# Two-layer encoder trunk with routed experts: one-hot products for two late experts, earlier combinations, powers ahead of gathers

## The chip, the core and the metric

The kernel is written for one core of a Trainium2 chip. TensorE (PE) multiplies matrices and transposes, VectorE (DVE), ScalarE (ACT) and GpSimd (POOL) do the elementwise work, and SyncE (SP), ACT and POOL issue the DMAs. Operands are float32. The metric is the device time of one execution in microseconds (us); it is lower for a faster kernel.

## The reference

768 tokens (256 of one request, 512 of another, 6 tiles of 128 rows) of width 1024 pass through two layers. Each layer adds a mixer of four branches and then a mixture of experts; a last RMSNorm gives the output. What matters here is the second half of a layer and the norms:

```
def rms_norm(x, g):
    y = x * rsqrt(mean(x * x, axis=-1) + 1e-6)
    return y * g

x = x + hybrid_mixer(rms_norm(x, norm_mix_g[l]), ...)
x = x + hierarchical_moe(rms_norm(x, norm_ffn_g[l]), ...)

# hierarchical_moe: best of 4 groups, then the best 2 of its 4 experts, with weights combine[s, e]
a = h @ w1[e]; b = h @ w3[e]                # 1024 -> 256
hid = silu(a) * b * combine[..., e]
y = sum over e of hid @ w2[e]               # 256 -> 1024
```

## The kernel before

The program is written per engine, and the engines meet only in semaphores. Nothing is scheduled by a planner around the change: the order of the code in each engine's function is the order of its queue. A layer runs through a head, a mixer and a tail. `x` holds the 6 tiles in SBUF.

**Head** (`head_sync`, `head_tensor`, `head_scalar`, `head_vector`, `head_gpsimd`). For each tile ACT squares the rows (`head_square`, L767), DVE takes the mean (`variance`, L856), POOL raises it to the power -0.5 (`power`, L967), DVE scales the rows into `hb` (`scale`, L874), PE transposes them (`turn`, L701) and ACT evicts them to `hT` (`evict`, L778). PE then projects tiles 0 and 3 directly (`tile`, L733, `project` evicts) and tiles 1-2 and 4-5 in pairs with seven products of half size (`pair`, L750), for which DVE forms sums of weights (`weights_sum`, L881) and of rows (`rows_sum`, L890). In layer 0 PE begins with filler matmuls (`keep_busy`, L707), and ACT copies the gain row from PSUM (L797).

**Tail** (`tail`). Tokens are scattered by expert into `blocks` in DRAM. The 16 experts are run in the order `ORDER`: eleven, then a loop over expert 14 and spare blocks (position `LOOP` = 11), then four late ones at positions 12 to 15 (`END` = 15). For each, PE transposes the rows (`turn_in`, L2175), multiplies up (L2183) and down (L2218), DVE forms the hidden rows (`hidden`, L2579 and L2583), and DVE and ACT evict half of the result each to `y_sb` (`rows_out`, L2588 and L2304); ACT stores it. Up to the loop the rows return to `blocks`; the four late results go to `late_dram`, 128 rows each (L2311).

When the loop is over POOL gathers for each tile the rows of its two experts (`gather`, L632) and DVE adds them with their weights (`combine`, L639). A row that went to a late expert has weight 0 there. It comes with a second gather: `late_slots` holds for each token its row in `late_dram` (or a row of zeros), POOL gathers it (`gather_late`, L648) and DVE adds it with `w_late` (`add_late`, L852). `split_late` (from L2562) computes both on DVE. The late gathers are the first thing that POOL does in the head of the next layer, or of the final norm: they wait for all four stores and all combinations.

Between layers all engines add to `layer_over`; SP waits for four, clears the semaphores of the layer and sets `cleared` (L2650), for which DVE, ACT and PE wait. ACT's load of the next layer's first weights into `ring` (L2357, 2 MB) runs meanwhile. After layer 1 the same head code runs once more with `layer == L`: only late additions, norm and the stores of the output.

## Time and profile before

| | us |
|---|---|
| median of 3 runs | 1969.98 (1969.86 to 1970.6) |
| the profiled execution | 1970.06 |
| its span | 1968.1 |
| PE busy | 1900.9 |
| DVE busy | 1134.0 |
| ACT busy | 477.6 |
| POOL busy | 400.8 |

The profile shows one execution. A group of instructions carries the line of the code, the engine, what it writes and reads, the count, and in brackets how long its engine sat idle before it and what ended that. PE records a float32 matmul as two passes, so a count there is twice that of the code for matmuls and the same for transposes. Layer 0 ends near 970 us, layer 1 near 1940.

### The profile page before, as it was taken

To read this page: it belongs to the slowest core of one execution; us is meant where nothing else is said; L and a number is where in the kernel's file an instruction comes from. 1 tells how busy PE (TensorE), PEld (TensorE's weight loads), DVE (VectorE), ACT (ScalarE), POOL (GpSimd) and SP (SyncE) were. 2 spreads that over 40 slices of the span, in tenths; PEclk is the share of its full clock that TensorE was granted. 3 is DMA by queue.
4 is the path that set the end of the run, shared out by engine and by line. 5 is a ranking of instruction groups with operands and counts; after the bars stand their busy time and mean duration, and the time that the engine had idled before them with its cause. 6 is when DMAs were issued, how large, how long until landed. Compare 5 with 4: busy or idle time off the path is not lost.

```text
span 1968.1 us, 25261 instructions
## 1 busy us (share of the span) xinstructions
PE 1900.9 (97%) x9038; PEld 1255.4 (64%) x9038; DVE 1134.0 (58%) x2171; ACT 477.6 (24%) x1048; POOL 400.8 (20%) x310
## 2 busy tenths in 40 slices
PE   9999999999999999999699999999999999999993
PEld 5655658756665546888465556586566655468882
DVE  4788732644786865111657886436457788641116
ACT  3133313343220011111132333132432300111112
POOL 2322233122220012000324222421222200210014
PEclk9999999999999999999899999999999999999997
DMA  4555677422328315999832111122223392179996
GB/s 179 207 200 203 229 277 269 176 95 84 128 94 323 149 41 212 405 404 368 329 108 115 75 75 75 43 86 81 86 86 118 127 347 91 70 273 423 384 372 240
DMA packets 77915, 376.32 MB, mean 191 GB/s; under 512 B 6705, under 2 KB 15281, under 8 KB 64578
## 3 DMA queue, kind: packets, MB, share of 16 engines
q1 hardware_dynamic: 43154, 260.35, 34.3%
q10 hardware_dynamic: 26000, 82.90, 11.0%
q0 software_dynamic: 8640, 31.46, 4.2%
q8 instruction: 75, 1.23, 0.3%
q14 instruction: 46, 0.38, 0.1%
HBM read 262.44 MB, written 113.30 MB: 191 GB/s over the span
## 4 chain that ended last, share of the span: by engine, by line
PE 87%; DVE 5%; DMA 5%; POOL 1%; issue 1%; ACT 1%; ACTq 0%; DVEq 0%; SPq 0%; POOLq 0%
PE bank L1038 41%; PE bank L2183 9%; PE bank L2043 8%; PE bank L2068 5%; PE bank L2218 4%; PE bank L1051 3%; PE bank L1064 2%; PE bank L1091 2%; PE bank L1129 2%; PE bank L750 2%; PE bank L1103 1%; DMA blocks<-ring,slots 1%; DMA gbuf<-blocks,slots 1%; PE bank L2175 1%; PE bank L1228 1%
## 5 line engine op out<-in xcount | busy, mean ns | idle before, releaser
L1038 PE MATMUL bank<-x,ring 128*128 128x384 f32 x1056 | 359.4, 489 | 2.3 <-issue 2.3
L1038 PE MATMUL bank<-hT,ring 128*128 128x384 f32 x1056 | 359.1, 489 | 0.1
L1038 PEld LDWEIGHTS bank<-x,ring 128*128 128x128 f32 x1056 | 195.4, 190 | 135.7 <-issue 12.5
L1038 PEld LDWEIGHTS bank<-hT,ring 128*128 128x128 f32 x1056 | 195.7, 190 | 134.6 <-issue 11.3
L1533 DVE SCALAR_TENSOR_TENSOR reg_a<-cvx,pp,reg_a 128x783 f32<-128x783 f32 x120 | 142.7, 1189 | 4.3
L1292 ACT ACTIVATE sums<-bank 128x384 f32<-128x384 f32 x132 | 64.9, 491 | 242.7 <-PE bank L1038 239.4
L2579 DVE SCALAR_TENSOR_TENSOR prob<-prob,bank 128x256 f32<-128x256 f32 x30 | 12.6, 421 | 179.0 <-ACT prob L2298 178.9
L1476 DVE SCALAR_TENSOR_TENSOR gbuf<-bank,sums 128x384 f32<-128x384 f32 x96 | 53.5, 557 | 86.5 <-PE bank L1038 78.6
L1813 POOL TENSOR_TENSOR ring<-dg,ring 128x512 f32<-128x512 f32 x24 | 34.1, 1421 | 257.0 <-PE bank L1038 257.0
L2266 ACT ACTIVATE prob<-x 128x1024 f32<-128x1024 f32 x12 | 12.7, 1057 | 291.7 <-DVE x L2431 291.7
L2043 PE MATMUL bank<-oT,wide 128*128 128x384 f32 x256 | 82.9, 486 | 0.0
L2043 PE MATMUL bank<-oT,reg_a 128*128 128x384 f32 x256 | 82.9, 486 | 0.0
L1787 POOL TENSOR_TENSOR ring<-ring 128x512 f32<-128x512 f32 x44 | 60.7, 1379 | 99.4 <-PE bank L1038 76.9
L1813 POOL TENSOR_TENSOR ring<-cvx,ring 128x512 f32<-128x512 f32 x20 | 25.5, 1273 | 241.4 <-PE bank L1038 241.4
L1306 ACT ACTIVATE gbuf<-gbuf,small 128x384 f32<-128x384 f32 x96 | 59.1, 615 | 56.1 <-DVE gbuf L1476 48.8
L2375 POOL TENSOR_TENSOR small<-small 128x1 f32<-128x1 f32 x12 | 6.8, 564 | 315.1 <-DVE small L2436 315.1
L2043 PEld LDWEIGHTS bank<-oT,reg_a 128*128 128x128 f32 x256 | 48.6, 190 | 33.9
L2043 PEld LDWEIGHTS bank<-oT,wide 128*128 128x128 f32 x256 | 48.6, 190 | 33.9
L1038 PE MATMUL bank<-x,dg 128*128 128x384 f32 x192 | 65.9, 486 | 0.0
L2068 PE MATMUL bank<-hT,oT 128*128 128x512 f32 x144 | 65.7, 595 | 0.0
L632 POOL DMA_INDIRECT ring<-blocks,slots x4 | 3.8, 962 | 302.4 <-SPq L2029 301.8
L1341 ACT ACTIVATE probT<-bank 128x256 f32<-128x256 f32 (+2 forms) x96 | 42.9, 447 | 92.2 <-PE bank L1103 89.2
(389 smaller groups left out, 3285.3 us busy)
## 6 DMA issues: line engine op xcount, KB each, us to landing
ring<-in_wd SPq DMA_DIRECT2D x26, 2048.0 KB, 9.6
blocks<-hT SPq DMA_DIRECT2D x16, 3072.0 KB, 22.3
gate_dram<-gbuf ACTq DMA_DIRECT2D x64, 384.0 KB, 2.3
ring<-gate_dram SPq DMA_DIRECT2D x16, 1536.0 KB, 7.3
ring<-in_we SPq DMA_DIRECT2D x8, 2048.0 KB, 14.8
hT<-blocks ACTq DMA_DIRECT2D x26, 512.0 KB, 9.7
wide<-in_we SPq DMA_DIRECT2D x6, 2048.0 KB, 24.8
oT<-in_we SPq DMA_DIRECT2D x6, 2048.0 KB, 22.8
```

What stands on the lines that cost most here:

```text
L1038: mm = nc.tensor.matmul(bank[i % 2][:, 0:HALF], w[:, k, :], a[:, k, :], start=(k == 0 and r in (0, 1, 3)), stop=(k == 3), skip_group_check ...
L1051: mm = nc.tensor.matmul(bank[i % 2][:, 0:BW], a[:, k, p * P:(p + 1) * P], w[:, k, :], start=(k == 0 and r in (0, 1, 3)), stop=(k == 3), sk ...
L1292: out(activate(sums[:, r // 2 if r < 3 else 0, :], b, ACT.Copy, scale=scale), i)
L1306: done(activate(c, c, ACT.Tanh, scale=0.5, bias=half(n)), cv_tanh if name == "cv" else None)
L1476: ins = stt(to, b, scale, held_rows, ALU.mult, ALU.add)
L1533: done(stt(y, src, w, y, ALU.mult, ALU.add), last)
L1787: done(tensor_(b12, b12, b11, ALU.subtract), t_done)
L1813: done(tensor_(b11, t2_of(name, g), b11, ALU.subtract), t_done)
L2043: mm = nc.tensor.matmul(branch_bank(q)[:, 0:HALF], wb_sb[m // 4][:, n, k, (m % 4) * P:(m % 4 + 1) * P], oT[:, 2 * n + k, half[hf]], start= ...
L2068: mm = nc.tensor.matmul(bank[out_bank[r]][:, :], a[:, k, p * P:(p + 1) * P], w[:, k, :], start=(k == 0 and r not in (2, 5)), stop=(k == 3) ...
L2183: mm = nc.tensor.matmul(bank[s][:, j * P:(j + 1) * P], up_w[slot][:, k, j * P:(j + 1) * P], xT[s][:, k, :], start=(k == 0), stop=(k == KD ...
L2218: mm = nc.tensor.matmul(y_bank(b)[c][:, :], hidT[s][:, k, :], down_w[slot][:, k, c * 512:(c + 1) * 512], start=(k == 0), stop=(k == 1))
```

## The change

- The last two late experts (positions 14 and 15) reach tiles 0 and 1 without a gather. `split_late` also forms, for each of the two tiles and experts, a 128x128 one-hot matrix times `w_late` (`at_end`); PE transposes the four (before the down product of position 14), ACT copies them to `sums`, and after the last expert PE multiplies them with `y_sb` (`end_product`) and DVE adds the result from PSUM (`add_end`). For rows of those experts `late_slots` of tiles 0 and 1 points to the row of zeros.
- The late gathers of tiles 0 and 1 then need only the first two late stores; they are issued at the end of the tail, into other places. DVE adds tile 0's before the last eviction and tile 1's after the border.
- DVE's combinations of tiles 3, 4 and 5 move ahead.
- In the next head POOL does the first power before the late gathers of tiles 2 and 3, the second before those of 4 and 5; DVE's weight sums, late additions and ACT's squares are put in another order.
- In layer 0 two of four fillers are left out, and ACT squares tile 1 before it copies the gain.
- `lsig_ln` and `ctanh_done`, `cz_done` and `cn_done`, `consts_done` and `params_in` are merged; two zero fills of `late_dram` are added at the start of layer 0.

DVE at the end of layer 0's tail and the start of layer 1's head; L639 and L645 are the combinations, L2588 and L2668 the evictions of positions 14 and 15, L852 and L871 late additions. Before:

```order
L639 SCALAR_TENSOR_TENSOR x<-wide,small,x 128x1024 x2
L2588 COPY hT<-bank 128x512
L639 SCALAR_TENSOR_TENSOR x<-wide,small,x 128x1024 x2
L2588 COPY hT<-bank 128x512
L639 SCALAR_TENSOR_TENSOR x<-cvx,small,x 128x1024
L639 SCALAR_TENSOR_TENSOR x<-gbuf,small,x 128x1024
L881 TENSOR_TENSOR wide<-ring 128x1024
L881 TENSOR_TENSOR wide<-ring,wide 128x1024
L881 TENSOR_TENSOR wide<-wide,ring 128x1024
L881 TENSOR_TENSOR wide<-ring,wide 128x1024
L852 SCALAR_TENSOR_TENSOR x<-reg_b,small,x 128x1024
```

and in the changed kernel:

```order
L645 SCALAR_TENSOR_TENSOR x<-wide,small,x 128x1024 x4
L2659 SCALAR_TENSOR_TENSOR prob<-prob,bank 128x256
L2663 TENSOR_TENSOR prob<-bank,prob 128x256
L645 SCALAR_TENSOR_TENSOR x<-cvx,small,x 128x1024
L645 SCALAR_TENSOR_TENSOR x<-gbuf,small,x 128x1024
L2668 COPY hT<-bank 128x512
L2709 SCALAR_TENSOR_TENSOR x<-dg,small,x 128x1024
L2668 COPY hT<-bank 128x512
L871 SCALAR_TENSOR_TENSOR x<-reg_a,small,x 128x1024
L878 TENSOR_TENSOR x<-bank,x 128x512 x2
```

The combination of tile 5 (`cvx`, `gbuf`) and a late addition now stand ahead of the two evictions, and the four sums of weights no longer come first in the head.

ACT at the start of layer 0; L767 and L778 are the squares, L797 and L812 the copies of the gain, L778 and L792 (`hT<-bank`) the evictions. Before:

```order
L767 ACTIVATE prob,small<-x 128x1024
L797 ACTIVATE probT<-bank 128x512 x2
L778 ACTIVATE hT<-bank 128x4x128 x2
L767 ACTIVATE prob,small<-x 128x1024 x2
L778 ACTIVATE hT<-bank 128x4x128 x2
```

and in the changed kernel:

```order
L778 ACTIVATE prob,small<-x 128x1024 x2
L812 ACTIVATE probT<-bank 128x512 x2
L792 ACTIVATE hT<-bank 128x4x128 x2
L778 ACTIVATE prob,small<-x 128x1024
L792 ACTIVATE hT<-bank 128x4x128 x2
```

The square of tile 1 moved ahead of the copies and of the first eviction.

The core of the diff (layer 0's order of DVE's sums, the merged semaphores and the zero fills are left out):

```
-                for n in range(4):
+                for n in range(2):
                     keep_busy(BW)
...
 def gather_late(pool, layer, t):
-            if t == 0:
-                pool.wait_ge(late_out, 16 * LATE * layer)
+            if t < BY_PRODUCT:
+                pool.wait_ge(late_out[0], 16 * (2 * layer - 1))
+                pool.wait_ge(combined, TOP * (T * (layer - 1) + 3))
+            else:
+                pool.wait_ge(late_out[0], 32 * layer)
+                pool.wait_ge(end_out, 16 * layer)
                 pool.wait_ge(combined, TOP * T * layer)
+            pool.wait_ge(late_out[1], 16 * layer)
...
 def evict(t):
                 act.wait_ge(ht_mm, t + 1)
+                if layer and t == 0:
+                    act.wait_ge(end_out, 16 * layer)
+                    act.wait_ge(late_out[0], 32 * layer)
...
             head_square(act, layer, 0)
             if layer == 0:
+                head_square(act, layer, 1)
                 act.wait_ge(h_done, 1)
...
             head_square(act, layer, 3)
-            head_square(act, layer, 4)
+            if layer == 0:
+                head_square(act, layer, 4)
             for r in (0, 2, 3):
                 pair(1, r)
             evict(3)
             pair(1, 6)
+            if layer:
+                head_square(act, layer, 4)
...
+            def add_end(t):
+                dve.wait_ge(end_mm, BY_PRODUCT * (layer - 1) + t + 1)
+                for c in range(2):
+                    xs = x[:, t, c * 512:(c + 1) * 512]
+                    done(tt(xs, end_bank[t][c][:, :], xs, ALU.add), x_new if c else None)
...
+            if layer:
+                add_late(1)
+                add_end(0)
+                variance(0)
+                scale(0)
+                add_end(1)
...
             if layer:
-                for n in range(4):
-                    weights_sum(n)
-                add_late(0)
-                variance(0)
-                scale(0)
-                add_late(1)
+                variance(1)
                 add_late(2)
+                scale(1)
+                norm(2)
+                weights_sum(0)
+                weights_sum(1)
...
             rows_sum(1, 0)
             rows_sum(1, 1)
+            if layer:
+                add_late(3)
             pair(1, 1)
...
-            for t in range(T - 1):
-                gather_late(pool, layer, t)
             pool.wait_ge(cleared, layer)
             pool.sem_inc(entered, 1)
             power(0)
-            gather_late(pool, layer, T - 1)
-            for t in range(1, T):
+            gather_late(pool, layer, 2)
+            gather_late(pool, layer, 3)
+            power(1)
+            gather_late(pool, layer, 4)
+            gather_late(pool, layer, 5)
+            for t in range(2, T):
                 power(t)
...
+                def end_product(t, n):
+                    for c in range(2):
+                        mm = nc.tensor.matmul(end_bank[t][c][:, :], end_rows[t][n], y_sb[n][:, c * 512:(c + 1) * 512],
+                                              start=n == 0, stop=n == 1)
+                    return mm
...
+                end_product(0, 0)
+                pe.wait_ge(y_ev, pos(END) + 1)
+                pe.wait_ge(y_ev_act, pos(END) + 1)
+                pe.sem_inc(layer_over, 1)
+                end_product(0, 1).then_inc(end_mm, 1)
+                end_product(1, 0)
+                end_product(1, 1).then_inc(end_mm, 1)
...
                 for b in range(LOOP + 1, NE):
+                    if b == LOOP + 3:
+                        combine(dve, layer, 3)
+                        combine(dve, layer, 4)
                     if b + 1 < NE:
                         hidden(b + 1)
...
+                    elif b == LOOP + 3:
+                        combine(dve, layer, 5)
+                    else:
+                        dve.wait_ge(gathered[0], 16 * (TOP + 1) * (layer + 1))
+                        done(stt(x[:, 0, :], y_late(0), w_late[:, 0:1], x[:, 0, :], ALU.mult, ALU.add))
                     rows_out(b)
```

## Rows read from the trace of the kernel before

**Rows 1.** The page's busy times by engine: us, share of the span, instructions.

```profile
PE 1900.9 (97%) x9038; PEld 1255.4 (64%) x9038; DVE 1134.0 (58%) x2171; ACT 477.6 (24%) x1048; POOL 400.8 (20%) x310
```

**Rows 2.** Instructions in order of time, layer border: start, us, engine, idle before.

```profile
962.29 3.60 PE L2218 MATMUL bank<-reg_a,prob 128*128 128x512 f32 x8
962.89 0.69 DVE L2588 COPY hT<-bank 128x512 f32<-128x512 f32 x1
...
963.61 0.33 ACTq L2311 DMA_DIRECT2D late_dram<-hT  x1
...
967.87 1.28 DVE L639 SCALAR_TENSOR_TENSOR x<-cvx,small,x 128x1024 f32<-128x1024 f32 x1 [1.04 <-DMA gbuf<-blocks,slots]
...
970.93 1.22 DVE L881 TENSOR_TENSOR wide<-ring 128x1024 f32<-128x1024 f32 x1 [0.46 <-SPq L2650]
...
978.08 1.06 ACT L767 ACTIVATE prob<-x 128x1024 f32<-128x1024 f32 x1 [11.56 <-DVE x L852]
979.04 0.19 ACT L767 ACTIVATION_READ_ACCUMULATOR prob<-x 128x1 f32 x1
...
981.61 1.94 PE L701 MATMUL bank<-consts,reg_a 128*128 128x128 f32 x8 [15.73 <-DVE reg_a L874]
```

**Rows 3.** The chain of waits there: start, us, what.

```profile
971.23 5.44 DMA reg_b<-late_dram,late_slots
```

**Rows 4.** Instructions in order of time, start of layer 0.

```profile
6.66 3.78 PE L707 MATMUL bank<-ones 128*128 128x256 f32 x8
...
8.41 1.08 ACT L797 ACTIVATE probT<-bank 128x512 f32<-128x512 f32 x2 [2.55 <-DVE reg_a L864]
...
10.23 1.34 PE L701 MATMUL bank<-consts,reg_a 128*128 128x128 f32 x8
...
11.61 1.09 ACT L778 ACTIVATE hT<-bank 128x512 f32<-128x512 f32 x2 [2.12 <-PE bank L701]
...
12.35 5.39 PE L733 MATMUL bank<-ring,hT 128*128 128x512 f32 x12 [0.78 <-ACT hT L778]
```

**Rows 5.** DMA issues between 2.3 and 2.9: count, KB each, us to landing.

```profile
x<-in_x_prompt SPq DMA_DIRECT2D x1, 512.0 KB, 8.2
```

**Rows 6.** PE's instructions in order of time, head of layer 1.

```profile
984.33 8.44 PE L733 MATMUL bank<-ring,hT 128*128 128x512 f32 x12 [0.78 <-ACT hT L778]
...
1000.05 5.42 PE L750 MATMUL bank<-wide,x 128*128 128x256 f32 x24 [0.36 <-ACT sums L790]
...
1015.60 1.09 PE L701 MATMUL bank<-consts,reg_a 128*128 128x128 f32 x8 [0.65 <-DVE reg_a L874]
```

**Rows 7.** Busy time by stretch; third from the end the granted clock, then DMA.

```profile
969.50:970.00 0.50, 0.00 (x0) 0.00 (x0) 0.50 (x1) 0.00 (x0) 0.00 (x0) 0.99 0.04 16
970.00:970.50 0.50, 0.00 (x0) 0.00 (x0) 0.47 (x1) 0.00 (x0) 0.00 (x0) 0.50 0.00 0
...
990.00:991.00 1.00, 1.00 (x3) 0.33 (x2) 0.91 (x1) 0.00 (x0) 0.06 (x1) 0.77 0.67 266
```

**Rows 8.** ACT and DVE in order of time, head of layer 1.

```profile
996.27 1.08 ACT L778 ACTIVATE hT<-bank 128x512 f32<-128x512 f32 x2 [0.27 <-PE bank L701]
...
997.44 0.69 DVE L890 TENSOR_TENSOR x<-hT 128x512 f32<-128x512 f32 x1 [4.74 <-ACT hT L778]
...
999.54 0.36 ACT L790 ACTIVATE sums<-bank 128x256 f32<-128x256 f32 x1
...
1010.44 1.36 DVE L830 TENSOR_TENSOR oT<-reg_b 128x1152 f32<-128x1152 f32 x1 [1.86 <-ACT reg_b L790]
```

**Rows 9.** DMA issues between 1925 and 1926, after the second late expert.

```profile
late_dram<-hT ACTq DMA_DIRECT2D x1, 512.0 KB, 5.7
```

**Rows 10.** Instructions in order of time, end of the program.

```profile
1942.03 0.94 POOL L648 DMA_INDIRECT reg_b<-late_dram,late_slots  x1 [14.40 <-DMA late_dram<-hT]
...
1962.43 2.60 DVE L874 SCALAR_TENSOR_TENSOR hT<-x,small,probT 128x1024 f32<-128x1024 f32 x2 [0.26 <-POOL small L967]
```

**Rows 11.** DVE in order of time, after the late slots are computed.

```profile
832.17 0.42 DVE L2579 SCALAR_TENSOR_TENSOR prob<-prob,bank 128x256 f32<-128x256 f32 x1 [4.34 <-ACT prob L2298]
```

More of the change, by code:

```diff
@@ L116 @@
 FROM_BLOCKS = T - 2
+BY_PRODUCT = 2
 ML_UNITS = [(hp, p) for hp in range(HEADS // 2) for p in range(T // 2)]
@@ L798, in head_scalar @@
             evict(0)
-            head_square(act, layer, 1)
+            if layer:
+                head_square(act, layer, 1)
             head_square(act, layer, 2)
@@ L1373, in gates @@
                 else:
-                    done(activate(r, r, ACT.Ln, bias=1.0), lsig_ln)
+                    done(activate(r, r, ACT.Ln, bias=1.0), ctanh_ln)
             def exptab(i):
@@ L1418, in ctanh @@
             def ctanh(i):
-                act.wait_ge(cz_done, 1)
-                done(activate(cvt, cvz, ACT.Tanh, scale=0.5), ctanh_done)
+                act.wait_ge(cz_cn, 1)
+                done(activate(cvt, cvz, ACT.Tanh, scale=0.5), ctanh_ln)
             for kind, i, key in steps:
@@ L1589, in cnorm @@
                 elif piece == 6:
-                    done(tt(z, z, row(R_CB, BW), ALU.add), cz_done)
+                    done(tt(z, z, row(R_CB, BW), ALU.add), cz_cn)
                 else:
-                    dve.wait_ge(ctanh_done, 1)
-                    done(stt(z, cvt, 1.0, z, ALU.add, ALU.mult), cn_done)
+                    dve.wait_ge(ctanh_ln, 1)
+                    done(stt(z, cvt, 1.0, z, ALU.add, ALU.mult), cz_cn)
             def bias(i, h):
@@ L2353, in tail_scalar @@
                         turn_in(b + 2)
+                    elif b + 1 < NE:
+                        act.wait_ge(xt_mm, pos(END) + 2)
+                        activate(sums[:, :, :].rearrange("p s c -> p (s c)")[:, 0:4 * P], bank[2][:, :], ACT.Copy).then_inc(xt_ev, 1)
                     rows_out(b)
@@ L2390, in tail_gpsimd @@
                     gather(pool, layer, t)
+                for t in range(BY_PRODUCT):
+                    gather_late(pool, layer + 1, t)
             def tail_vector(dve):
@@ L2574, in split_late @@
                     done(tt(w_both, w_both, w_in, ALU.subtract))
+                    for t in range(BY_PRODUCT):
+                        for n in range(2):
+                            done(ts_(at_end[t][n], slot_no, end_slot[:, n, t:t + 1], w_late[:, t:t + 1], ALU.is_equal, ALU.mult),
+                                 table_done if t and n else None)
                 def hidden(b):
```

106 lines of the change are left out of this document (67 added, 39 removed).

## Prediction

> **What bounds the kernel now.** Read first the busy times by engine: TensorE (PE) works for 97% of the span and no other engine for more than 58% [rows 1]. So only PE's holes count: the change can save where PE waits and can cost where it makes PE wait. Next the chain of waits around the border of the two layers, then the instructions in order of time there. PE's last product of layer 0 ends at 965.9 (962.29 + 3.60), and its first of layer 1 starts at 981.61 after 15.73 us of idleness, by far its longest hole [rows 2]. The chain through it: VectorE (DVE) combines tile 5 from 967.87 on, when the second of its gathers lands; the semaphores are cleared 0.46 us after DVE's last step; POOL's first late gather takes 5.44 us [rows 3]; and from ACT's square of tile 0 (978.08) to the first transposes (981.61) go 3.5 us [rows 2]. Two more places are touched: the first 14 us, and the run-out after layer 1, where PE has nothing left to do.
>
> **The start, term A.** Two of four filler matmuls go. Eight recorded passes took 3.78 us [rows 4], so PE's first transposes may start at 8.55 instead of 10.23. That alone would let ACT evict them sooner. But the change also puts ACT's square of tile 1 ahead of the gain copies and of that eviction, and tile 1 lands 8.2 us after an issue at 2.5, so at 10.7 [rows 5]. The SP queue's order up to there isn't touched. From 10.7: square 1.06 + 0.19 as at 978.08 [rows 2] (12.0), the gain copies 1.08 as at 8.41 (13.1), then the eviction, which began at 11.61 before [rows 4]. The first projection follows the start of the eviction by 0.74 us (11.61 to 12.35), so it starts at 13.85: 1.5 us later. Everything in this head hangs on PE from there on, so the 1.5 us stay. Beside it stands the clock. Before, PE worked without a pause from 0.95 and its eight transposes at 10.23 took 1.34 us, between the 1.94 that they take at 981.61 and the 1.09 at 1015.60 [rows 2, 6]: the clock rose among them, nearly 10 us after PE began. At the border it rose between 990 and 991 (mean 0.77) [rows 7], some 9 us after 981.61. Now PE works until about 10.4, some 9.5 us, and then has nothing until 13.85. The rows can't say whether that brings the clock up. If not, the twelve passes of the projection cost 8.44 us as at 984.33 and not 5.39 as at 12.35 [rows 4, 6], 3.05 more. A lies between +1.5 and +4.6; I take the middle, +3.0.
>
> **The border of the layers, term B.** What moved: tiles 0 and 1 no longer wait for the last two late experts' stores and a gather; DVE does all combinations before the last expert's rows, and the combinations of tile 5 stand ahead of the eviction of the last expert but one. Their second operand still lands at 967.8, since nothing ahead of it in its queue changes. So: second product 1.28 to 969.15, eviction 0.69 to 969.9, the late addition to tile 0 1.28 to 971.2 (its gather, issued when the second late store has landed, lies behind the same queue and should be in), the last eviction 0.69 to 971.9, ACT's store issue 0.33 to 972.3, the clearing 0.46 to 972.75 [rows 2]. After it: late addition to tile 1 1.28 (974.05), two additions from PSUM at 0.69 (975.5), and the same 3.5 us to the first transposes: 979.0, against 981.61. Gain 2.6.
>
> PE's new products are eight instructions like the four that take 3.60 at 962.29, so 6.9 us. The first pair starts at 969.9 when the rows are evicted, the second at 971.95 and ends at 973.7, before 974.05, so it is hidden; the other four end at 977.1, before 979.0. The four transposes of the one-hot rows (half of eight in 1.04 to 1.94) stand ahead of the last two down products, where PE waits for DVE later anyway; ACT's copy of them (0.60) too.
>
> These products also break the hole: PE is idle from about 966.4 to 969.9, 3.5 us, and for about 2 us before the transposes. The clock fell at 970.0, 4.1 us after the last product (0.99 before 970.0, 0.50 after) [rows 7]. By that row a hole of 3.5 us is still short enough, and layer 1 starts at the full clock: 3.05 on the projection and 0.85 on the eight transposes, 3.9 together. The Trainium skill (TensorE: Matmul & The Clock Gate, HAM oscillation — how this bites in real kernels) speaks against this term: an engine that waits between groups of matmuls finds its clock halved at the start of every group. By the row the sum is the one below; by that rule it would lose these 3.9, and no run here has such a short hole to decide it.
>
> Against that stand two new waits. ACT now squares tile 3 ahead of PE's third product (it needs the row sums), and tile 3's late addition was moved behind the first two row sums. Before, from the eviction at 996.27: 1.08, two squares of 1.25, the copy at 999.54, PE at 1000.05 with 0.36 idle [rows 6, 8]. Now: eviction, two row sums (2 x 0.7, to 998.9 on that scale), late addition 1.28 (1000.2), square 1.25 (1001.4), copy 0.36, PE at 1002.0: 1.95 later. Two weight sums that DVE had done in the hole now lie before the row sums and add about 0.4. Later two late additions (2.56) stand ahead of the rotary work, where DVE idled 1.86: 0.7 more [rows 8]. Queued behind the gathers' wait: tile 2's gather is issued after the first power (975.5 + 2.1 + 0.3 = 977.9) and lands 5.44 later, 983.3; its addition ends at 984.7 and tile 1's scaling at 986.0, when PE asks for it (transposes 1.1 and eviction 0.74 to 980.9, then 5.39: 986.3). So there is no slack, and I put 0.5 for a gather that lands later. B = -2.6 - 3.9 + 1.95 + 0.4 + 0.7 + 0.5 = -2.9.
>
> **The run-out, term C.** PE is done and every step is on the path. The second late store, issued at 1925.9, lands 5.7 us later [rows 9] and lets POOL gather tile 0's late rows: 1937.4; addition and eviction to 1939.4, issue and clearing to 1940.2, tile 1's addition to 1941.5. PE's second pair ends only at 1941.85. Additions to 1943.3; square, variance and power 2.1 (the 3.53 from 978.08 to 981.61 less a scaling): 1945.4. Only then are tiles 2 to 5 gathered, with the first landing at 1951.1; before, the first gather went out at 1942.03 [rows 10]. From there nine passes of 1.28, four variances of 0.15, three waits for POOL of 0.27 and a last power with nothing to hide it, about 14.0 in all: 1965.1, against 1965.03 (1962.43 + 2.60) [rows 10]. C = +0.1, from -0.7 (a gather in 4.7) to +1.5 (one in 7).
>
> The one-hot rows cost DVE ten small operations per layer, about 2 us, right before a stretch where it idled 4.34 us [rows 11]: nothing, and 2 us per layer at most if that cover went. The semaphores that were merged change no order.
>
> **The sum.** The profiled execution took 1970.06 (span 1968.1 and 1.96 around it), 0.08 above the median. 1970.06 + 3.0 - 2.9 + 0.1 = 1970.26, against the median 1970.2.
>
> **The rivals.**
> Slower: PE's clock is down at both places. It decides at a hole of 3.5 us that is as good as the 4.1 of the row, and at 9.5 us of work that is not the 10. Then A is 4.6, and at the border the first two pairs of products take 3.45 us each instead of 1.72: the second ends at 976.8, 2.75 after DVE asks for it, so B is -0.15. Sum +4.55: 1974.5. For it: the fall at 970.0 is nearly where the new work begins. Against: half of it can happen without the other, which stays inside 3.9 us.
>
> Faster: tile 5's second gather lands early. Before, the third late store went out at 963.6 into the same engines; now it waits for that very gather. If the gather lands before 963, the last eviction follows PE, the second pair ends at 969.8 and not 973.7, and the border starts 4.2 earlier: 1966.0, or 1964.5 with a warm start. Against: the 2 MB load of the next layer's first weights fills the engines till then. The Trainium skill (DMA: Bandwidth & Descriptors, Queues, rings and completion order) has each engine take turns between queues; the store stood behind that load in ACT's queue, so by it the gather would land no earlier.
>
> The change doesn't do what it says at the start: tile 1 is there when ACT asks, the head gains the 1.5 us that the fillers held, and A is -1.5: 1965.7. Against it stands the 8.2 us landing, in a queue that isn't changed.
>
> **How the numbers follow.** 0.2% is 3.9 us, about what a measurement of this kernel can tell from no change. The forecast 0.65; it holds the cases of the two clocks that lie around it (both up 1.5 - 2.9 + 0.1, 1968.7; only the border's up 4.6 - 2.9 + 0.1, 1971.8; only the start's up 1.5 - 0.15 + 0.1, 1971.4). Then the slower rival 0.15, the early gather 0.10, the early tile 0.04, an unseen wait 0.06 (half of it slower by over 0.2%). Faster 0.14, same 0.68, slower 0.18. Range: 1966.4 (an early gather) to 1974.3 (both clocks nearly down).
>
> **What would show it.** In the changed profile: ACT's second square at 10.7 and the first projection near 13.85; PE idle for 3 to 4 us before the first pair of products and again before the border's transposes, these near 979; a PE wait of some 2.5 us for ACT's sums in the head of layer 1; the last scaling ending about 1965 when the start's shift is taken off. It is wrong if the first projection starts before 12.4, if the products begin before 968, or if the late gather of tile 2 lands over 2 us later than 983.3.

## The result and the profile after

| kernel | median us | runs | lowest to highest |
|---|---|---|---|
| before | 1970.05 | 7 | 1968.78 to 1972.43 |
| changed | 1975.06 | 7 | 1972.31 to 1980.50 |

The changed kernel is slower: ratio 1.0028, 95% interval 1.0018 to 1.0038, which is 5 us. The forecast was 1970.2 and its range ended at 1974.3. The profiled execution of the changed kernel took 1974.67 us (span 1971.7), 4.6 more than that of before.

Where the time went is read best by stretches. The table cuts each trace at six starts (in either layer the first product of the mixer, the first branch product and the down products of the looped expert) and at the end of the span. Each cell is the length of a stretch less its length in the trace of before, which is 58.00, 542.37, 316.94, 114.35, 541.50, 316.09 and 78.85 us. The rows below the first are the experiments of the next section. The changed kernel's row sums to 3.6 us; the other 1.0 of the 4.6 lies outside the span (2.97 us there, 1.96 before).

| profile | start, to mixer 0 | mixer 0 | merge, routing, experts 0 | late experts, border, head of layer 1 | mixer 1 | merge, routing, experts 1 | late experts, run-out | sum |
|---|---|---|---|---|---|---|---|---|
| changed | +0.89 | -0.74 | +1.26 | -1.05 | +0.45 | -0.13 | +2.92 | +3.6 |
| e1_fill | +1.55 | +0.14 | +1.12 | -2.82 | +0.27 | +1.31 | +2.53 | +4.1 |
| e2_gathers | +1.60 | -0.80 | +1.60 | -3.86 | +0.26 | -0.03 | +2.53 | +1.3 |
| e3_start | -0.68 | -0.15 | +0.10 | +1.13 | +0.22 | +2.78 | +2.50 | +5.9 |
| e5_gathers | +1.40 | -0.32 | +1.01 | -1.11 | +0.24 | +0.34 | +0.04 | +1.6 |
| e6_rows | +3.17 | -0.47 | +1.27 | -1.40 | +0.69 | +0.46 | +5.48 | +9.2 |
| e7_all | -0.66 | -0.85 | +1.00 | -1.51 | -0.19 | +2.60 | +2.81 | +3.2 |
| e9_best | -0.66 | +0.23 | +0.24 | -5.42 | +0.93 | +1.63 | +1.15 | -1.9 |
| e11_border_alone | +0.56 | +0.22 | +2.14 | -1.91 | -0.16 | +1.95 | +0.50 | +3.3 |
| e12_border_filled | +0.33 | -0.65 | +1.05 | -0.53 | +0.85 | +2.38 | +0.67 | +4.1 |
| e4_before_fill | -0.13 | -0.07 | +0.61 | -5.14 | -0.15 | +2.61 | +0.47 | -1.8 |
| e8_start_alone | +4.24 | -0.40 | +0.60 | -2.05 | +0.47 | -0.04 | +0.08 | +2.9 |
| e10_start_fill | +0.33 | -0.36 | -0.08 | -1.31 | -0.12 | -0.08 | -0.68 | -2.3 |

The start of the changed kernel, in order of time (PE and ACT):

```profile
8.53 1.93 PE L712 MATMUL bank<-consts,reg_a 128*128 128x128 f32 x8
8.79 1.06 ACT L778 ACTIVATE prob<-x 128x1024 f32<-128x1024 f32 x1 [2.88 <-DMA x<-in_x_prompt]
...
11.54 7.12 PE L744 MATMUL bank<-ring,hT 128*128 128x512 f32 x12 [1.07 <-ACT hT L792]
```

Tile 1 landed by 8.79 here, 1.9 us before the 10.7 that the prediction took. So the first projection starts at 11.54, ahead of the 12.35 of before, but its twelve passes take 7.12 instead of 5.39 us [rows 4]. The granted clock can't be read from its column in this stretch of the trace: it stands at 1.00 also where eight transposes took 1.93 us, which at full clock take some 1.06. The lengths of the passes tell it.

The border, in order of time:

```profile
964.14 3.60 PE L2260 MATMUL bank<-reg_a,prob 128*128 128x512 f32 x8
967.68 1.28 DVE L645 SCALAR_TENSOR_TENSOR x<-cvx,small,x 128x1024 f32<-128x1024 f32 x1 [5.34 <-DMA gbuf<-blocks,slots]
970.32 0.69 DVE L2668 COPY hT<-bank 128x512 f32<-128x512 f32 x1
971.11 8.62 PE L2310 MATMUL bank<-hT,sums 128*128 128x512 f32 x16 [3.38 <-issue]
976.41 1.42 DVE L878 TENSOR_TENSOR x<-bank,x 128x512 f32<-128x512 f32 x2 [1.38 <-PE bank L2310]
...
981.39 1.06 PE L712 MATMUL bank<-consts,reg_a 128*128 128x128 f32 x8 [1.66 <-DVE reg_a L900]
983.23 5.39 PE L744 MATMUL bank<-ring,hT 128*128 128x512 f32 x12 [0.78 <-ACT hT L792]
...
992.22 3.62 PE L761 MATMUL bank<-ring,hT 128*128 128x256 f32 x16
997.92 7.11 PE L761 MATMUL bank<-wide,x 128*128 128x256 f32 x24 [2.09 <-ACT sums L804]
...
1015.97 1.09 PE L712 MATMUL bank<-consts,reg_a 128*128 128x128 f32 x8 [1.46 <-DVE reg_a L900]
```

The hole of 15.73 us [rows 2] is gone, and layer 1's first transposes and projection run in 1.06 and 5.39 us instead of 1.94 and 8.44 [rows 2, 6]. But two other groups are slow now: the end products (8.62 for sixteen passes, where eight take 3.60), on which DVE waits 1.38 us, and the 24 passes at 997.92 (7.11 where before they took 5.42). The windows of the changed kernel say why (start and end, length, us; busy us and instructions of PE, its weight loads, DVE, ACT and POOL; then the granted clock, where 1 is 2.4 GHz and 0.5 is 1.2 GHz; the share of the DMA engines and GB/s):

```profile
970.00:971.00 1.00, 0.00 (x0) 0.00 (x0) 0.97 (x3) 0.00 (x0) 0.00 (x0) 0.88 0.00 0
971.00:972.00 1.00, 0.89 (x1) 0.50 (x2) 1.00 (x2) 0.53 (x1) 0.00 (x0) 0.50 0.15 61
...
997.00:998.00 1.00, 0.08 (x1) 0.11 (x1) 0.09 (x1) 0.78 (x3) 0.00 (x0) 1.00 0.80 319
998.00:999.00 1.00, 1.00 (x3) 0.83 (x4) 0.97 (x2) 0.00 (x0) 0.00 (x0) 0.53 1.48 418
```

The clock fell twice: at the end of the hole of 3.38 us and just behind that of 2.09 us.

The run-out (POOL and DVE):

```profile
1946.03 1.28 DVE L900 SCALAR_TENSOR_TENSOR hT<-x,small,probT 128x1024 f32<-128x1024 f32 x1 [0.69 <-POOL small L1000]
1946.20 1.97 POOL L659 DMA_INDIRECT reg_b<-late_dram,late_slots  x1 [0.20 <-issue]
...
1953.55 1.28 DVE L871 SCALAR_TENSOR_TENSOR x<-reg_b,small,x 128x1024 f32<-128x1024 f32 x1 [3.34 <-DMA reg_b<-late_dram,late_slots]
...
1956.43 1.53 POOL L1000 TENSOR_TENSOR small<-small 128x1 f32<-128x1 f32 x1 [3.13 <-DVE small L882]
```

The gather of tile 2 is issued beside DVE's scaling of tile 0 and its issue takes 1.97 us; before, alone, it took 0.94 [rows 10]. It lands 7.35 us after it began, and DVE waits 3.34 us for it. The trace shows the same of POOL's powers: 1.53 beside DVE's scaling, 0.57 when DVE stands. The Trainium skill (SBUF — State Buffer, Who interferes with whom) says that a DVE operation with two inputs in SBUF and a GpSimd operation that reads SBUF contend for one shared pair of ports, which only one of them holds at a time. By that rule the issue waits for the scaling, and these rows agree: 1.97 us from 1946.20 end 0.86 behind the scaling's end at 1947.31. The trace of before already had such a row, which the prediction did not use:

```profile
1952.24 1.28 DVE L874 SCALAR_TENSOR_TENSOR hT<-x,small,probT 128x1024 f32<-128x1024 f32 x1 [0.28 <-POOL small L967]
1952.39 1.98 POOL L648 DMA_INDIRECT reg_b<-late_dram,late_slots  x1 [0.19 <-issue]
```

### The profile page after: what moved, and what is told of

It reads as the page before. It is cut to its first block, busy times and chain, and to the rows that moved or that the text cites. A ratio compares the mean times of both kernels' runs of the same rounds, so it can differ in the third digit from the quotient of the medians.

```text
span 1971.7 us, 25392 instructions
## 1 busy us (share of the span) xinstructions
PE 1916.1 (97%) x9074; PEld 1261.9 (64%) x9074; DVE 1142.6 (58%) x2199; ACT 478.2 (24%) x1050; POOL 401.0 (20%) x310
## 3 DMA queue, kind: packets, MB, share of 16 engines
HBM read 263.49 MB, written 114.35 MB: 192 GB/s over the span
## 4 chain that ended last, share of the span: by engine, by line
PE 89%; DVE 5%; DMA 3%; issue 2%; ACT 1%; POOL 1%; SPq 0%; ACTq 0%; POOLq 0%; DVEq 0%
PE bank L1073 41%; PE bank L2225 9%; PE bank L2085 8%; PE bank L2110 5%; PE bank L2260 5%; PE bank L1086 4%; PE bank L1099 2%; PE bank L1126 2%; PE bank L1164 2%; PE bank L761 2%; PE bank L1138 1%; PE bank L1263 1%; PE bank L2217 1%; PE bank L2234 1%; PE bank L1196 1%
```

## The experiments

"Before" is timed beside each group of runs: 1970.28 us (25 runs) for e1 to e4, 1969.85 (29) for e5 to e8, 1970.55 (33) for e9 to e12; runs of different groups are compared by their ratios. The profiled execution is one of the runs, so a profile and a median can differ. Unused products are matmuls of a constant into a free bank that nothing reads. The theories at the outset: the clock in TensorE's new holes (1), or the new order of gathers and additions (2).

**e1_fill: fill two of the holes.**

```diff
+                for n in range(3): (512 columns, layer 0's end only)
                 pe.wait_ge(y_ev, pos(END))
                 end_product(0, 0)
...
+                if layer and t == 1 and r == 2:
+                    for n in range(4): keep_busy(BW)
```

> The changed kernel (1975.06 us) with TensorE kept at work on unused products in two of its holes in layer 1's border and head: three of 512 columns ahead of the end products (hole of 3.38 us) and four of 256 columns ahead of pair 1's third product (hole of 2.09 us). Theory 1, the clock falls in these holes: the granted clock stays at full speed at 970 to 974 and at 998 to 1001, the end products take about 6.9 instead of 8.62 us and the 24 passes of the pair 5.4 instead of 7.11, DVE's wait of 1.38 us for the first product goes; time about 1972.0 (1.4 + 1.7 less), and the runs lie closer together. Theory 2, the order of gathers and additions costs the time: the passes get shorter but the waits for DVE, ACT and the transfers take their place, time 1974.5 to 1975.5.

Measured: 1974.98 us (7 runs), ratio 1.0028, interval 1.0018 to 1.0039. In order of time on PE:

```profile
973.51 7.40 PE L2313 MATMUL bank<-hT,sums 128*128 128x512 f32 x16 [1.80 <-DVE hT L2675]
...
999.11 5.42 PE L764 MATMUL bank<-wide,x 128*128 128x256 f32 x24 [0.35 <-ACT sums L807]
...
1015.59 1.09 PE L712 MATMUL bank<-consts,reg_a 128*128 128x128 f32 x8 [1.47 <-DVE reg_a L903]
```

Both groups run at full clock, and the border with the head takes 1.77 us less than in the changed kernel's profile (-2.82 against -1.05). The time did not follow: the same profile lost 1.44 us more behind it, in layer 1's routing. So the clock's part in the two holes is shown in the trace and not in the median, which is the one that theory 2 gave. Theory 1 alone does not make the 5 us.

**e2_gathers: two gathers ahead of the first power.**

```diff
-            power(0)
             gather_late(pool, layer, 2)
             gather_late(pool, layer, 3)
+            power(0)
             power(1)
             gather_late(pool, layer, 4)
```

> The changed kernel with the late gathers of tiles 2 and 3 issued ahead of the first power in both heads (the powers of tiles 0 and 1 then stand together). Theory 2: in the run-out the gather of tile 2 is issued as its store lands and not beside DVE's scaling (0.96 instead of 1.97 us, lands in 5.4 instead of 7.35 us), DVE's wait of 3.34 us falls to under 1 us; time about 1972 (some 3 us less). Theory 1: the run-out is no part of the loss, the first power of the border comes up to 1 us late; 1974.5 to 1976.

Measured: 1973.19 us (12 runs), ratio 1.0017, interval 1.0007 to 1.0028. The gathers and the last of the additions in the run-out:

```profile
1941.92 0.94 POOL L659 DMA_INDIRECT reg_b<-late_dram,late_slots  x1 [8.12 <-DMA late_dram<-hT]
...
1950.69 0.98 POOL L659 DMA_INDIRECT reg_b<-late_dram,late_slots  x1 [0.18 <-issue]
...
1960.71 1.28 DVE L871 SCALAR_TENSOR_TENSOR x<-reg_b,small,x 128x1024 f32<-128x1024 f32 x1 [2.18 <-DMA reg_b<-late_dram,late_slots]
```

The wait for tile 2 is gone, but the gathers of tiles 4 and 5 go out only at 1950.69, behind the second power, and tile 5 waits 2.18 us instead. The run-out stays at +2.53: the wait moved. The ratio still fell from the changed kernel's 1.0028 to 1.0017 (the intervals overlap); in this profile what is shorter than in the changed kernel's is the border (-3.86), where the hole before the end products is 2.16 us and the 24 passes, behind one of 2.17, take 5.42.

**e3_start: the old start of layer 0.**

```diff
-                for n in range(2):
+                for n in range(4):
                     keep_busy(BW)
...
-                head_square(act, layer, 1)   (ahead of the gain copies)
+            head_square(act, layer, 1)       (behind evict(0))
...
                 norm(1)
+                norm(2)
                 weights_sum(0)
                 weights_sum(1)
-                norm(2)
```

> The changed kernel with the start of layer 0 as in the kernel before: four unused products, the second square behind the first eviction, tile 2's scaling ahead of the weight differences. Both theories: the first projection starts about 0.8 us later again but warm (twelve passes in about 5.4 instead of 7.12 us), the first product of the mixer comes 0.9 us earlier; time 1974.1 if nothing else hangs on it. Were the start a gain that the clock of this one profile hid, the time would be 1975.5 to 1977.

Measured: 1975.80 us (5 runs), ratio 1.0033, interval 1.0020 to 1.0046. The start is back (-0.68 in the table), and the time is not: 1975.80 lies in the range named for a start that is a gain. On PE at the border:

```profile
969.46 10.09 PE L2308 MATMUL bank<-hT,sums 128*128 128x512 f32 x16 [3.88 <-issue]
...
997.96 7.11 PE L761 MATMUL bank<-wide,x 128*128 128x256 f32 x24 [2.09 <-ACT sums L804]
```

The code of the border is that of the changed kernel, and the stretch is 2.2 us longer (+1.13 against -1.05): here the clock was down through nearly all of the products (10.09). Layer 1's routing took 2.78 more than in the trace of before. A single stretch of one code thus differs by 2 us and more between executions; what a term is worth needs several profiles or a median.

**e4_before_fill: ten unused products in the old hole of 15.7 us.**

```diff
+            if layer:
+                for n in range(10):
+                    keep_busy(512)
             turn(0)
```

> The kernel before (1970.05 us) with ten unused products of 512 columns on TensorE behind the layer border, ahead of layer 1's first transposes, in its hole of 15.7 us. Theory 1: the head of layer 1 starts at full clock, the transposes take 1.06 instead of 1.94 us and the first projection's twelve passes 5.4 instead of 8.44: up to 3.9 us less, about 1966.5. Theory 2: the head follows DVE and ACT, its waits grow by what the passes lose: 1969.0 to 1970.0.

Measured: 1968.62 us (11 runs), ratio 0.9992, interval 0.9984 to 1.0001.

```profile
970.20 10.30 PE L707 MATMUL bank<-ones 128*128 128x512 f32 x20 [3.90 <-SPq L2653]
980.79 1.09 PE L701 MATMUL bank<-consts,reg_a 128*128 128x128 f32 x8 [0.29 <-DVE reg_a L877]
982.66 5.39 PE L733 MATMUL bank<-ring,hT 128*128 128x512 f32 x12 [0.78 <-ACT hT L781]
```

The head starts at full clock and gains what the prediction priced at 3.9 (the stretch is 5.14 shorter than in the trace of before). In the profile 2.61 of it is gone again in layer 1's routing; the median keeps 1.7, between the two theories, and the interval reaches 1.0001, so it is not clear of noise.

**e5_gathers: two gathers ahead of each of the first two powers.**

```diff
-            power(0)
             gather_late(pool, layer, 2)
             gather_late(pool, layer, 3)
-            power(1)
+            power(0)
             gather_late(pool, layer, 4)
             gather_late(pool, layer, 5)
+            power(1)
```

> The changed kernel with the late gathers of tiles 2 and 3 ahead of the first power and those of tiles 4 and 5 ahead of the second, in both heads (in e2_gathers the last two were issued some 8 us behind the first two and tile 5's addition waited 2.18 us for its landing). Theory 3, the run-out's loss comes from gathers that stand behind powers: from the end of the last down products to the end of the span the run-out takes 33 to 34 us as changed and would take some 31 to 31.5 now, with no wait of DVE over 1 us for a gather; time about 2 us below that of the changed kernel, 1972.5 to 1973.5. Theory 4, the run-out is held by its chain of addition, square, power and scaling (about 3.17 us a tile): an earlier landing only moves the wait, the run-out stays within 0.5 us of the 33 to 34.

Measured: 1972.49 us (12 runs), ratio 1.0019, interval 1.0010 to 1.0029.

```profile
1944.19 0.94 POOL L659 DMA_INDIRECT reg_b<-late_dram,late_slots  x1 [8.13 <-DMA late_dram<-hT]
...
1951.10 1.28 DVE L871 SCALAR_TENSOR_TENSOR x<-reg_b,small,x 128x1024 f32<-128x1024 f32 x1
```

No addition waits for a gather any more, and the run-out is that of before (+0.04 instead of +2.92). In the profile theory 3 holds: the run-out's loss is the place of the gathers. The times do not show it by themselves: e2, whose run-out stayed at +2.53, came out at 1.0017 and this run at 1.0019.

**e6_rows: evictions ahead of tile 5's combination.**

```diff
-                    elif b == LOOP + 3:
-                        combine(dve, layer, 5)
-                    else:
+                    elif b == END:
+                        rows_out(b)
+                        combine(dve, layer, 5)
...
+                    if b < END:
                         rows_out(b)
```

> The changed kernel with DVE's evictions of the last two experts ahead of tile 5's combination instead of behind it. Theory 1 (holes of TensorE in the border): the end products follow the last down products at once, with no hole of 3.4 us and at full clock (6.9 to 7.0 us instead of 8.62), tile 0's addition from the products starts 1.4 to 1.8 us earlier against the last down products, the first transposes of layer 1 likewise; 1973.0 to 1974.0. Rival, the border is held by tile 5's combination and the clearing of the semaphores: evictions ahead only delay these by 0.7 us, time 1975 to 1976.

Measured: 1977.41 us (5 runs), ratio 1.0039, interval 1.0026 to 1.0052, the slowest, and above both expectations.

```profile
970.13 7.03 PE L2310 MATMUL bank<-hT,sums 128*128 128x512 f32 x16
...
981.61 1.94 PE L712 MATMUL bank<-consts,reg_a 128*128 128x128 f32 x8 [4.45 <-DVE reg_a L900]
984.33 8.35 PE L744 MATMUL bank<-ring,hT 128*128 128x512 f32 x12 [0.78 <-ACT hT L792]
...
1942.63 1.27 DVE L645 SCALAR_TENSOR_TENSOR x<-cvx,small,x 128x1024 f32<-128x1024 f32 x1
```

The products follow at once and at full clock (7.03). But PE has done its work early and now waits 4.45 us ahead of the transposes, where the clock falls: 1.94 and 8.35, as before. The hole was moved, not closed. And in the run-out tile 5's operands land early, so DVE now does its two combinations at 1942.6, behind the last eviction, and not while PE still works: +5.48. Tile 1 came late in this profile (the first projection starts at 13.85), which is the +3.17 of its start.

**e7_all: the old start, e6's evictions, tile 0's product addition first, e5's gathers, e1's second filler.**

```diff
-                add_late(1)
                 add_end(0)
+                add_late(1)   (layer 1; not in the run-out)
```

> All of it together: the start as before, evictions ahead of tile 5's combination, tile 0's product addition ahead of tile 1's late addition in layer 1, the late gathers two by two ahead of the first and second power, and four unused products ahead of pair 1's third product. If the terms add (start 1.4, border and head 3 to 4 with full clock, run-out 2): 1975.06 - 7 = about 1968, faster than the kernel before by some 2 us. If the losses sit in what the kernel shares with the one before (routing stage, where the clock fell for 3.4 or 10.2 us by run): 1973 to 1975.

Measured: 1973.03 us (11 runs), ratio 1.0016, interval 1.0007 to 1.0025.

```profile
977.00 1.94 PE L712 MATMUL bank<-consts,reg_a 128*128 128x128 f32 x8 [4.32 <-DVE reg_a L901]
...
979.72 8.39 PE L744 MATMUL bank<-ring,hT 128*128 128x512 f32 x12 [0.78 <-ACT hT L795]
```

The transposes start 4.61 us earlier than in the trace of before (4.10 against the looped expert). The hole ahead of them leaves them and the projection as slow as before (1.94 and 8.39), so the 3.9 of a warm start are not gained, and e6's late combinations keep the run-out at +2.81. Layer 1's routing is 2.60 longer. The time is in the range of the second expectation.

**e8_start_alone: the new start in the kernel before** (the reverse of e3's diff).

> The kernel before with the new start of layer 0 alone (two unused products instead of four, second square ahead, two weight differences ahead of tile 2's scaling). Theory 1: twelve passes of the first projection take some 7.1 instead of 5.4 us since the clock is up later, the first product of the mixer starts at about 59.4 instead of 58.0, time about 1971.5 (1.4 us more than before). Rival, the cold passes are made good by the earlier start (0.8 us) and by DVE's waits: the mixer starts within 0.3 us of 58.0 and the time is 1970.0.

Measured: 1972.35 us (11 runs), ratio 1.0013, interval 1.0004 to 1.0021.

```profile
8.53 1.94 PE L701 MATMUL bank<-consts,reg_a 128*128 128x128 f32 x8
11.27 1.06 ACT L767 ACTIVATE prob<-x 128x1024 f32<-128x1024 f32 x1 [5.36 <-DMA x<-in_x_prompt]
...
14.02 7.96 PE L733 MATMUL bank<-ring,hT 128*128 128x512 f32 x12 [3.55 <-ACT hT L778]
```

Here tile 1 came late (ACT squares it at 11.27, in the changed kernel's profile at 8.79): PE waits 3.55 us and starts at 14.02 (the prediction: 13.85), and its twelve passes take 7.96. The start alone costs 2.5 us.

**e10_start_fill: three unused products in that hole.**

```diff
             turn(0)
+            if layer == 0:
+                for n in range(3):
+                    keep_busy(BW)
```

> e8_start_alone (the new start of layer 0 in the kernel before) with three unused products of 256 columns between tile 0's transposes and its first projection, where TensorE idled 1 to 3.6 us. If the start's loss is the clock that rises later or falls again in that hole: the twelve passes take 5.4 us instead of about 7, the mixer starts 0.5 to 1.5 us behind the kernel before instead of 4.2 as in e8_start_alone's profile or 0.9 to 1.6 as in most others, time 1970.0 to 1971.0. If the loss is the square's move behind tile 1's landing: the mixer stays 1.5 to 4 us late, time 1972 as e8_start_alone.

Measured: 1970.48 us (11 runs), ratio 1.0002, interval 0.9993 to 1.0011.

```profile
10.31 2.60 PE L707 MATMUL bank<-ones 128*128 128x256 f32 x6
12.74 5.31 PE L733 MATMUL bank<-ring,hT 128*128 128x512 f32 x12
```

Twelve passes in 5.31 us, the mixer 0.33 us late, and in the median the loss is gone. So what the new start costs is in the main the clock: fewer fillers and an idle PE behind them. In this profile tile 1 came early (the projection starts at 12.74), so it does not show what a late tile costs.

**e11_border_alone: the changed kernel with the old start (e3) and e5's gathers.** What is left is the border.

> The changed kernel with the old start and with the late gathers two by two ahead of the first and second power: what is left of the change is the border and the head of layer 1. By the three terms as the profiles show them (start 0, run-out 0, border and head between -1 and +1): 1969 to 1971. If the start is no loss (e3_start undid it and stayed at 1975.8): 1972.5, as e5_gathers.

Measured: 1972.18 us (11 runs), ratio 1.0006, interval 0.9997 to 1.0015.

```profile
972.90 7.35 PE L2308 MATMUL bank<-hT,sums 128*128 128x512 f32 x16 [3.66 <-issue]
...
998.59 7.08 PE L761 MATMUL bank<-wide,x 128*128 128x256 f32 x24 [2.09 <-ACT sums L804]
```

1.2 us by the ratio, between the two expectations (the median alone, 1972.18, is near the second, that the start is no loss), and the interval holds 1. This time the clock held through the hole of 3.66 us (7.35) and fell behind that of 2.09 (7.08). Its span is 3.3 us longer than that of before though the border is 1.91 shorter: the two routing stretches took 2.14 and 1.95 more. By the ratios e5 with the old start is 2.6 us faster (1.0019 to 1.0006), but the two intervals overlap.

**e12_border_filled: e11 with e1's fillers.**

> e11_border_alone with e1_fill's unused products in the two holes of TensorE. If the clock's falls in these holes are what took the border's gain: 1.8 to 3 us less than e11_border_alone, about 1967.5. If not: the same as e11_border_alone.

Measured: 1971.95 us (11 runs), ratio 1.0011, interval 1.0002 to 1.0020: no gain over e11.

```profile
966.89 2.75 PE L2318 MATMUL bank<-ones 128*128 128x512 f32 x6
970.64 7.40 PE L2311 MATMUL bank<-hT,sums 128*128 128x512 f32 x16 [1.00 <-DVE hT L2673]
980.14 1.20 PE L712 MATMUL bank<-consts,reg_a 128*128 128x128 f32 x8 [2.11 <-DVE reg_a L901]
982.12 8.19 PE L744 MATMUL bank<-ring,hT 128*128 128x512 f32 x12 [0.78 <-ACT hT L795]
```

Two holes are filled, and the clock falls at the third, ahead of the transposes (2.11 us idle): the projection takes 8.19. With holes left, which of them it is differs from one execution to the next: e5 and e11 have one code at the border, and the clock fell at two of its holes in e5 and at one in e11. By its expectation the run speaks against the falls in these two holes as what took the border's gain; with the third hole's fall in their place it can't decide.

**e9_best: e7 with the run-out's order mended and the third hole filled too.**

```diff
+            if layer:
+                for n in range(4): (512 columns)
             turn(0)
...
+                        if layer + 1 == L:
+                            combine(dve, layer, 5)   (in the run-out as changed)
```

> e7_all with two mends: DVE evicts the last two experts ahead of tile 5's combination at the border only (in layer 1's run-out it does so behind it, as in the changed kernel), and four unused products of 512 columns stand ahead of layer 1's first transposes, in the hole of 4.3 us that e7_all's profile has there. If holes are what the clock falls in: the first transposes and the first projection of layer 1 take 1.06 and 5.4 us instead of 1.94 and 8.39 in e7_all (3.9 less), the run-out is back at that of the kernel before (2.8 less): 1973.0 - 6.7 = 1966.5, faster than the kernel before. Rival, what is gained in the head is given back in layer 1's routing stage, as in the profiles of e4_before_fill and e7_all (2.4 us each from the head to the last loop expert): 1968.5 to 1970.

Measured: 1970.21 us (11 runs), ratio 1.0003, interval 0.9994 to 1.0012.

```profile
972.83 3.61 PE L770 MATMUL bank<-ones 128*128 128x512 f32 x8
977.25 1.09 PE L712 MATMUL bank<-consts,reg_a 128*128 128x128 f32 x8 [0.81 <-DVE reg_a L905]
979.12 5.39 PE L744 MATMUL bank<-ring,hT 128*128 128x512 f32 x12 [0.78 <-ACT hT L799]
```

and its window over the whole border and head:

```profile
940.00:1030.00 90.00, 86.42 (x402) 60.53 (x401) 63.56 (x69) 22.79 (x44) 26.88 (x23) 1.00 0.60 222
```

The clock stays up, and the stretch is 5.42 us shorter than in the trace of before. It is the best of the changed ones, 2.8 us below e7; what the third filler has of that and what the run-out (+1.15 instead of +2.81) was not tried apart. It does not beat the kernel before: its profile gives back 3.7 us in mixer, routing and run-out of layer 1. The lowest median is that of e4, which is the kernel before with one hole filled.

## Why the prediction was wrong

Two terms failed: B, which took a hole of 3.5 us as short enough for the clock, and C, which priced the gathers of the run-out as if POOL were undisturbed. The three terms, by the ratios of the runs (0.01% is 0.2 us):

| term | predicted | measured | by |
|---|---|---|---|
| A, start | +3.0 (1.5 to 4.6) | +2.6 (+0.8 to +4.1) | e8 against before; e5 against e11 also 2.6 |
| B, border and head | -2.9 | +1.2 (-0.6 to +3.0) | e11 against before |
| C, run-out | +0.1 (-0.7 to +1.5) | +1.8; +2.5 to +2.9 in the profiles | changed against e5 |
| sum | +0.2 | +5.6 | changed against before: 5.5 (3.5 to 7.5) |

With A from e5 and e11 the three terms add up by construction, so their sum proves nothing; e8's 2.6 is the one measured apart, and C's 1.8 is not clear of noise in the times (1.0018 to 1.0038 against 1.0010 to 1.0029). B stands here for all that is left of the change in e11, the routing stretches with it. One run speaks against A: e3 took the new start out of the changed kernel and came out no faster (1.0033, interval 1.0020 to 1.0046; the change less A would be 1.0015). Its profile shows the start back at its old length and 5.1 us lost elsewhere (border 2.2, layer 1's routing 2.9 more than in the changed kernel). Why it lost them stays open.

**A came out near its size, half by luck.** It was 1.5 us for an eviction that waits for tile 1, and half of 3.05 for the clock. The square of tile 1 does hold the eviction, but the landing is not the 10.7 of one row: the projection started at 11.51 to 12.29 in four of the six profiles with the new start and no filler behind the transposes, which is before the 12.35 of before, and at 13.85 and 14.02 in the other two, where the prediction had 13.85. On average it starts 0.2 us late and its passes take 7.3 us, 1.9 more than 5.39: the first half came to little, the second to more than was put down for it. The sign named for a failure ("first projection before 12.4") came up in the changed profile, and yet the mixer started 0.89 late, since the passes took 7.12. So did the sign of the gather of tile 2, in the border: it landed at 986.03, 2.7 us after 983.3 (1.4 of it since layer 0 ended later), without a wait of PE behind it.

**B failed at one step**: "By that row a hole of 3.5 us is still short enough, and layer 1 starts at the full clock". The second half came true in this profile (1.06 and 5.39). The first did not: the clock fell between 970 and 971, in a hole of 3.38 us, so that the products took 1.3 to 1.6 us longer than at full clock (8.62 against 7.35 in e11, behind such a hole, and 7.03 in e6). And it fell again behind the hole of 2.09 us, which I had priced as a wait (+1.95) and not as a fall. Term by term in the changed profile: the transposes start 1.63 earlier against the last looped expert (predicted 2.6; DVE's wait of 1.38 for the cold products is the difference, less 0.4); from there to the first pair -3.63 (predicted -3.9 + 0.5); PE's wait for the sums +1.72 (predicted 1.95 + 0.4); the cold passes +1.69, not predicted; the rotary work's additions +0.81 (predicted 0.7). That is -1.04, and the table has -1.05. In this trace the two falls take back some 3 of the 3.9 us that layer 1's warm start gives. That they also make the time is not shown: e1 and e12 filled both holes, and their ratios did not fall (1.0028 as before the filling, and 1.0011 after 1.0006).

I had one row of a clock that fell after 4.1 us of idleness [rows 7] and read it as a bound. The rule that I cited against this term, from the Trainium skill (TensorE: Matmul & The Clock Gate, HAM oscillation — how this bites in real kernels), says that waits between groups of products make each group start slow. The traces agree with it in part: of the nine profiles with the changed border in which a hole was left, the clock fell at one or two of the holes in eight (as in the changed kernel's windows above, e3's 10.09, e6's 1.94, e12's 8.19) and held at the others; in e1, which left the third open, it held; in e9, with all three filled, it stayed up throughout.

The other half of B's miss lies in the trace of before. Its stretch of 114.35 us was the longest of three with that code: e8's was 2.05 and e10's 1.31 shorter. A gain counted from one such profile was counted from its worst case. On average the stretch is 1.4 us shorter than in the trace of before in the five profiles with the changed border and no filler or new eviction order there (-3.86 to +1.13), and 1.1 in the three with the code of before: in the profiles the border gains next to nothing, where 2.9 was forecast.

**C was mis-sized**, at +0.1, where the changed kernel's run-out is 2.9 longer: the step that failed is a gather that lands 5.44 us after it is issued by a free POOL. The gather was issued beside DVE's scaling, which the prediction's own order put there ("Only then are tiles 2 to 5 gathered"): 1.97 instead of 0.94 us to issue, 7.35 to land, some 1.3 us late after the shift of PE's work is taken off (1953.55 less 1.12, against 1951.1). The one-hot transposes, costed at nothing because "PE waits for DVE later anyway", cost 0.44 us in layer 1, where nothing follows that PE could wait for. The last scaling to the end of the span took 0.8 more (3.87 against 3.07), and the chain of tiles 0.3. e5, which moved only the gathers, has the run-out of before.

**The rivals.** The slower one (clock down at both places, 1974.5) has the outcome and part of the cause: the clock was down at both places, but its A was 4.6 and its run-out 0.1. The early gather of tile 5 did not come (it landed at 967.7, as before [rows 2]), and so not the faster one. The third, a tile 1 that is there when ACT asks (A -1.5), came in part: ACT waited 2.88 us for it, the projection began 0.81 early, and its slow passes took that back.

**Still open.** Layer 0's routing stretch is 1.0 to 1.6 us longer in the five profiles with the changed tail and the new start (+0.1 to +2.1 in those with the old start), and layer 1's is either near that of before or 1.3 to 2.8 longer. There it goes with the start: 1.6 to 2.8 longer in six of seven profiles with the old start (not in that of before), between -0.1 and +0.5 in six of seven with the new one (not in e1). That fits e3, whose regained start was lost there, and not e8, whose time shows the start's loss; with fourteen profiles it may be chance, and no run tested it. In the changed profile PE waits there for the first block rows:

```profile
772.90 0.33 SPq L2036 DMA_DIRECT2D hT<-blocks  x1
...
776.14 3.68 PE L2161 MATMUL bank<-consts,hT 128*128 128x128 f32 x16 [1.90 <-DMA hT<-blocks]
```

In the trace of before the same load went out at 771.72, since the rows scattered ahead of it landed in 8.1 and not 8.6 us, and PE took it up without a wait; it waited 1.68 us for the next rows at 789.01 instead, where the changed kernel does not wait for them. Whether the change has a part in that was not tried.

## What to carry to other kernels

A row in which the clock fell bounds nothing on the other side: a hole shorter than the one seen must be priced both ways, and all holes of a stretch together, since with one filled the clock can fall at the next (e12). What a stretch costs is taken from several profiles of it where they are to be had; here one code's border varied by 2 us. A gather must be issued as soon as its source has landed, ahead of a small operation that waits for another engine, and not at the moment when DVE runs its two-input work; in the run-out that was worth some 2 us of the profile.

## What the runs showed of the hardware

The granted clock fell from full to half in a hole of 3.38 us (changed) and just behind one of 2.09 us (changed, e3, e5, e11: 7.08 to 7.11 us for the passes behind it), and held through holes of 3.66 us (e11) and 2.17 us (e2) in others: the length of one hole did not decide it. A POOL gather issued beside DVE's scaling took 1.97 us to issue instead of 0.94, and a power 1.53 instead of 0.57. The landing of the second 512 KB tile at the start differed by 2.5 us between executions with the same order of issue (ACT, which waits for it, started at 8.79 in the changed kernel and at 11.27 in e8).
